# Holding each pair of weight loads until the pair two ahead of it has landed

## The chip, the cores and the metric

One Trainium2 chip; the kernel runs on 8 of its cores at once, four on each of two dies. Each core executes the same program on its own 64 tokens, and the cores exchange nothing. The metric is the device time in microseconds of the slowest core.

Each core has a TensorE (PE in the profile), a VectorE (DVE), a ScalarE (ACT), a GpSimd (POOL), a SyncE (SP) that here only issues transfers, and 16 DMA engines that carry the transfers from HBM. A transfer that SP issues is split over all sixteen DMA engines; each of them adds 1 to the transfer's semaphore when its share is in place, so a full landing is 16.

## The reference, cut to what matters

One transformer-like block for x of 512 tokens by 1024 channels and a memory of 256 tokens, all float32:

```python
h = rms_norm(x, norm_mix_pre)
qa, ka, va, qx, pin, gl = split(h @ w_in)              # w_in: 1024 x 5376
ya = window_attention(qa, ka, va, rel_bias, sinks) @ w_branch_a
yx = memory_attention(qx, mk, mv) @ w_branch_x         # mk, mv = rms_norm(mem) @ w_mem_kv
yp = multiscale_pool(pin, w_pool_map, pool_scale) @ w_branch_p
g  = sigmoid(gl)
x  = x + rms_norm((g0 * ya + g1 * yx + g2 * yp) @ w_out, norm_mix_post)
h  = rms_norm(x, norm_ffn_pre)
f  = (silu(h @ w_ffn_gate) * (h @ w_ffn_up)) @ w_ffn_down   # D_FF = 2816
x  = x + rms_norm(f, norm_ffn_post)
```

With 64 tokens on a core, every core reads all the weights once: 70 pieces of 128 partitions by 2048 float32, 1 MB each, and each piece serves a few matmuls.

## The kernel before

The weights lie in HBM as one array of pieces, in the order in which TensorE uses them. On the chip there are 16 slots of one piece each (`slots`, `SLOTS = 16`); piece p goes to slot p % 16. TensorE adds 1 to `piece_used` after the last matmul that reads a piece.

The order of the loads is written out by hand in `RUNS` (lines 51 to 54): pieces 0 and 1 alone, then 28 pairs (pieces 2 and 3, 4 and 5, up to 56 and 57), each one transfer of 2 MB into two neighbouring slots, then pieces 58 to 66 alone. The last three pieces (67 to 69, `PARTS`) come in nine smaller transfers. `ARRIVAL[p]` gives for each piece the slot whose semaphore tells of its landing and the count to wait for: 16 for each transfer that has used the slot so far.

SP runs the whole load stream (lines 220 to 243), and nothing but it: first x, then the entries of `RUNS` through `load_run`, with the memory rows issued behind pair 2 and the pool map behind pair 4, then the parts, and at the end one of the two stores of the result. The only thing that holds a load back is its slot: from the first reuse of a slot on, `load_run` waits until `piece_used` shows that the piece 16 places earlier is done with (line 223). So SP issues the first 16 pieces at once, and later ones as slots come free.

TensorE waits for a piece in `arrived(p)` with the same `ARRIVAL` entry. Its order of work: kv, pool and query projections (pieces 0 to 6, lines 547 and 534), memory keys and values (7, 8 and 11, 12; lines 588 and 597) and the cross queries (9, 10), gates (13 to 24), the three branch projections (25 to 32), the output projection (33 to 36), eleven FFN chunks of two pieces (37 to 58), and the down projection (59 to 69, line 748), whose last columns are followed by the final norm and the stores. ACT issues three small loads at the start on a queue of its own, and the other store.

Of the kernel before, what the change touches and what calls it, by code (L numbers as in the profile page):

```python
# [52 lines left out]
GROUP, PAIRED = 2, range(2, 58)  # L53
# [3 lines left out]
ARRIVAL = {}  # L57
# [22 lines left out]
def encoder_chunk(nc, x, mem, weights, row, smalls, rel_taps, w_map, out):  # L80
    base = 16512
    at = [base]
    place = {}

    def sb(name, shape, offset=None):
        size = 4 * int(np.prod(shape[1:]))
        if offset is None:
            offset = at[0]
            at[0] += (size + 31) // 32 * 32
        place[name] = offset  # L90
        return nc.alloc_sbuf_tensor_at(name, shape, F32, offset=offset)
# [21 lines left out]
    mask, count, sink = sb("mask", [P, KEYS]), sb("count", [P, POOL_GROUPS, CHUNK]), sb("sink", [P, PAIRS])  # L113
# [30 lines left out]
    with ExitStack() as ctx:  # L144
# [3 lines left out]
        def sem(name):  # L148
            return ctx.enter_context(nc.semaphore(name))
# [8 lines left out]
        slot_in = [sem(f"slot_in{i}") for i in range(SLOTS)]  # L158
# [59 lines left out]

        @block.sync
        def _(sp):  # L220
            def load_run(first, n):
                if first + n > SLOTS:
                    sp.wait_ge(piece_used, first + n - SLOTS)
                at = first % SLOTS
                rows = weights[P * first:P * (first + n), :].rearrange("(p n) c -> p (n c)", n=n)
                sp.dma_start(slots[:, at:at + n, :].rearrange("p n c -> p (n c)"), rows).then_inc(slot_in[at], 16)

            sp.dma_start(x_rows[:, :], x).then_inc(x_in, 16)
            for first, n in RUNS:
                load_run(first, n)  # L230
                if first <= 2 < first + n:
                    sp.dma_start(mem_rows[:, :, :], mem.rearrange("(p m) d -> p m d", m=MT)).then_inc(mem_in, 16)
                if first <= 4 < first + n:
                    sp.dma_start(map_w[:, :, :], w_map.rearrange("p (g d) -> p g d", g=POOL_GROUPS)).then_inc(map_in, 16)
            for p in PARTS:
                sp.wait_ge(piece_used, p - SLOTS + 1)
                for i in range(len(PARTS[p]) - 1):
                    cols = slice(PARTS[p][i], PARTS[p][i + 1])
                    sp.dma_start(raw[p % SLOTS][:, cols], weights[P * p:P * p + P, cols]).then_inc(part_in[p, i], 16)

            sp.wait_ge(result_ready, 1)
            sp.dma_start(out[:, 0:512], x_own[0:CHUNK, :]).then_inc(stored, 16)
            sp.wait_ge(stored, 32)
# [627 lines left out]
```

## Time and profile before

| | |
|---|---|
| median of 3 runs | 238.66 us (237.95 to 239.18) |
| profiled execution, its own time | 238.21 us |
| its span on the slowest core (5) | 236.4 us |
| spans of the 8 cores | 233.3 to 236.4 us |
| mean granted TensorE clock, core by core | 0.976, 0.941, 0.856, 0.858, 0.860, 0.862, 0.857, 0.859 |
| TensorE busy on core 5 | 214.2 us (91%) |
| weight queue, share of the 16 engines' span | 94.1%, 75.37 MB |

The clock is given as a share of 2.4 GHz. The span runs from the first to the last instruction of a core; 1.8 us of the profiled execution's time lie outside it. All rows are of core 5 unless a group says otherwise. "DMA share" is the mean busy share of a core's 16 DMA engines: 1.00 is all sixteen busy all the time (the scale allows a few hundredths over it). The time to landing of a transfer runs from its issue to the last of its sixteen landings, so it includes the time for which it stands in the queue behind others.

### The profile page before, as it was taken

To read this page: it belongs to the slowest core of one execution; us is meant where nothing else is said; L and a number is where in the kernel's file an instruction comes from. 1 tells how busy PE (TensorE), PEld (TensorE's weight loads), DVE (VectorE), ACT (ScalarE), POOL (GpSimd) and SP (SyncE) were. 2 spreads that over 40 slices of the span, in tenths; PEclk is the share of its full clock that TensorE was granted. 3 is DMA by queue.
4 is the path that set the end of the run, shared out by engine and by line. 5 is a ranking of instruction groups with operands and counts; after the bars stand their busy time and mean duration, and the time that the engine had idled before them with its cause. 6 is when DMAs were issued, how large, how long until landed. Compare 5 with 4: busy or idle time off the path is not lost.

```text
span 236.4 us, 2990 instructions; the slowest of 8 cores (233.3 to 236.4 us)
## 1 busy us (share of the span) xinstructions
PE 214.2 (91%) x1319; PEld 120.9 (51%) x1319; DVE 29.9 (13%) x65; ACT 33.6 (14%) x83; POOL 7.7 (3%) x24
## 2 busy tenths in 40 slices
PE   1989999999999999999999969599999999996762
PEld 0368865588754533543333222455555565774541
DVE  0520144001142002000001230300000000000003
ACT  4110400100160112131010000103112112300001
POOL 1000106000000000000000000100000000000000
PEclk9999988888888888888888888668888899999999
DMA  6999999999999999999999999999999999999921
GB/s 196 305 317 353 352 327 335 349 338 349 349 335 344 341 345 344 338 338 349 333 347 338 349 330 349 344 345 335 335 347 330 334 342 341 353 341 320 270 80 44
DMA packets 7806, 75.74 MB, mean 320 GB/s; under 512 B 1137, under 2 KB 1393, under 8 KB 2673
## 3 DMA queue, kind: packets, MB, share of 16 engines
q1 hardware_dynamic: 7424, 75.37, 94.1%
q8 instruction: 10, 0.16, 0.4%
q10 hardware_dynamic: 370, 0.19, 0.3%
q14 instruction: 2, 0.02, 0.0%
HBM read 75.29 MB, written 0.26 MB: 320 GB/s over the span
## 4 chain that ended last, share of the span: by engine, by line
PE 81%; DMA 14%; DVE 3%; ACT 0%; issue 0%; POOL 0%; ACTq 0%; SPq 0%; DVEq 0%
PE z L534 46%; DMA slots<-in_weights 12%; PE u L588 7%; PE s L597 7%; PE z L547 6%; PE t L579 3%; PE s L641 2%; DMA row_in<-in_row 2%; PE u L616 1%; PE s L748 1%; PE u L710 1%; PE s L668 1%; PE t L609 1%; PE s L624 1%; DVE x_own L494 1%; PE t L611 1%
## 5 line engine op out<-in xcount | busy, mean ns | idle before, releaser
L534 PE MATMUL z<-slots,hT 128*64 128x256 f32 x352 | 47.8, 433 | 0.6 <-DVE hT L507 0.6
L534 PE MATMUL z<-slots,xT 128*64 128x512 f32 (+1 forms) x160 | 39.6, 650 | 0.0
L534 PEld LDWEIGHTS z<-slots,hT 128*64 128x64 f32 x352 | 27.4, 155 | 17.5 <-issue 4.0
L748 PE MATMUL s<-slots,fT 128*64 128x128 f32 (+1 forms) x176 | 18.6, 330 | 6.3 <-DMA slots<-in_weights 6.3
L534 PEld LDWEIGHTS z<-slots,xT 128*64 128x64 f32 x160 | 12.4, 156 | 21.8 <-issue 20.3
L748 PEld LDWEIGHTS s<-slots,fT 128*64 128x64 f32 x176 | 12.1, 136 | 11.2 <-issue 5.2
L588 PE MATMUL u<-memT,slots 128*128 128x256 f32 x64 | 17.3, 438 | 0.0
L597 PE MATMUL s<-slots,memT 128*128 128x512 f32 x32 | 17.3, 703 | 0.0
L588 PEld LDWEIGHTS u<-memT,slots 128*128 128x128 f32 x64 | 14.0, 222 | 3.4 <-issue 1.0
L547 PE MATMUL z<-slots,xT 128*128 128x256 f32 x48 | 13.6, 451 | 0.8 <-DVE xT L383 0.8
L547 PEld LDWEIGHTS z<-slots,xT 128*128 128x128 f32 x48 | 10.9, 232 | 3.2 <-DVE xT L383 1.2
L295 ACT ACTIVATE z_rows<-z,x_rstd 128x256 f32<-128x256 f32 x11 | 5.2, 474 | 44.6 <-PE z L534 37.1
L597 PEld LDWEIGHTS s<-slots,memT 128*128 128x128 f32 x32 | 6.9, 222 | 8.9 <-issue 8.9
L514 DVE TENSOR_TENSOR fT<-silu_gate,t 128x128 f32<-128x128 f32 x11 | 3.2, 288 | 50.6 <-ACT silu_gate L359 50.6
L534 PE MATMUL z<-slots,mergedT 128*64 128x512 f32 x32 | 8.6, 702 | 0.8 <-DVE mergedT L489 0.8
L748 PE MATMUL z<-slots,fT 128*64 128x128 f32 x88 | 8.7, 273 | 0.0
L534 PE MATMUL z<-slots,oaT 128*64 128x512 f32 x32 | 8.6, 699 | 0.0
L579 PE MATMUL t<-ident,z_rows 128*128 128x128 f32 x33 | 7.4, 313 | 0.0
L609 PE MATMUL t<-row_in,ones 1*64 1x384 f32 x4 | 2.9, 868 | 5.0 <-DMA row_in<-in_row 5.0
L579 PEld LDWEIGHTS t<-ident,z_rows 128*128 128x128 f32 x33 | 3.8, 147 | 6.5 <-issue 6.2
L748 PEld LDWEIGHTS z<-slots,fT 128*64 128x64 f32 x88 | 5.8, 137 | 0.0
L534 PEld LDWEIGHTS z<-slots,mergedT 128*64 128x64 f32 x32 | 2.5, 156 | 6.1 <-issue 5.0
(142 smaller groups left out, 134.2 us busy)
## 6 DMA issues: line engine op xcount, KB each, us to landing
slots<-in_weights SPq DMA_DIRECT2D x28, 2048.0 KB, 26.0
slots<-in_weights SPq DMA_DIRECT2D x11, 1024.0 KB, 30.1
slots<-in_weights SPq DMA_DIRECT2D x4, 512.0 KB, 29.0
mem_rows<-in_mem SPq DMA_DIRECT2D x1, 1024.0 KB, 20.0
slots<-in_weights SPq DMA_DIRECT2D x3, 256.0 KB, 24.2
x_rows<-in_x SPq DMA_DIRECT2D x1, 512.0 KB, 3.7
map_w<-in_w_map SPq DMA_DIRECT2D x1, 256.0 KB, 25.6
slots<-in_weights SPq DMA_DIRECT2D x2, 128.0 KB, 18.3
```

The lines of the kernel that those rows point to most:

```text
L295: act.activation(rows_of(name)[:, 0:cols], z_of(name)[:, 0:cols], ACT.Copy, scale=scale).then_inc(z_copied, 1)
L494: return dve.scalar_tensor_tensor(out=x_own[:, :], in0=y_rows[:, :], scalar=stats[rstd][:, 0:1], in1=x_own[:, :], op0=ALU.mult, op1=ALU.add)
L514: dve.tensor_tensor(fT[:, 2 * i:2 * i + 2, :], silu_gate[i % 2][:, :, :], up, ALU.mult).then_inc(f_ready, 1)
L534: ins = pe.matmul(dst[CHUNK * b:CHUNK * b + CHUNK, :], rows, w[:, at + size * b:at + size * b + size], start=first, stop=last)
L547: ins = pe.matmul(z_of(name)[:, 0:256], xT[:, k, :], w[:, 256 * k:256 * k + 256], start=(k == 0), stop=(k == KT - 1))
L579: ins = pe.transpose(t_of(name)[:, P * j:P * j + P], rows[:, P * j:P * j + P], ident[:, :])
L588: ins = pe.matmul(u[:, h // 2, N_MEM * (h % 2):N_MEM * (h % 2) + N_MEM], w[:, at:at + P], memT[:, k, :], start=(k == 0), stop=(k == KT - 1))
L597: ins = pe.matmul(s[:, m, :], memT[:, k, P * m:P * m + P], w[:, at:at + 512], start=(k == 0), stop=(k == KT - 1))
L609: pe.matmul(t[0][half, 0:SINKS], ones[:, :], row_in[:, 0:SINKS], start=True, stop=True)
L611: ins = pe.matmul(t[1][half, 0:REL_SPAN + TAPS], ones[:, :], row_in[:, BUCKETS:BUCKETS + REL_SPAN + TAPS], start=True, stop=True)
L641: ins = pe.matmul(s[CHUNK * h:CHUNK * h + CHUNK, g // 16, cols], hot[:, TAPS * g:TAPS * g + CHUNK], taps[:, :, PAIRS * h:PAIRS * h + PAIRS ...
L748: ins = pe.matmul(down_bank(lo, hi)[CHUNK * b:CHUNK * b + CHUNK, :], fT[:, j, :], w[:, at + apart * b:at + apart * b + hi - lo], start=(j ...
```

## The change

A helper `landed(p)` lets SP wait for the semaphore of the transfer that brings piece p, up to its full count. `load_run` calls it ahead of its other wait for each pair from piece 4 on, with the piece four places earlier: pair 6 waits until pair 2 (pieces 2 and 3) has landed on all sixteen engines, pair 8 for pair 4, and so on to pair 56, which waits for pair 52. Pair 4 waits for piece 0. That is 27 waits. Pieces 0 and 1, pair 2, the single pieces 58 to 66 and the parts have no such wait. The waits for the slots stay, and so does the order of the transfers.

```diff
         @block.sync
         def _(sp):
+            def landed(p):
+                at, count = ARRIVAL[p]
+                sp.wait_ge(slot_in[at], count)
+
             def load_run(first, n):
+                if first in PAIRED and first >= 4:
+                    landed(first - 4)
                 if first + n > SLOTS:
                     sp.wait_ge(piece_used, first + n - SLOTS)
                 at = first % SLOTS
```

## Rows read from the trace of the kernel before

**Rows 1.** The page, head and part 2: span; DMA share and rate in 40 slices.

```profile
span 236.4 us, 2990 instructions; the slowest of 8 cores (233.3 to 236.4 us)
...
DMA  6999999999999999999999999999999999999921
GB/s 196 305 317 353 352 327 335 349 338 349 349 335 344 341 345 344 338 338 349 333 347 338 349 330 349 344 345 335 335 347 330 334 342 341 353 341 320 270 80 44
```

**Rows 2.** The view of the cores: span and mean granted clock.

```profile
core 0: 234.2 us, clock 0.976
...
core 5: 236.4 us, clock 0.862
...
die 1 (median of its cores): 234.7 us, clock 0.859
```

**Rows 3.** Busy time by stretch on all cores, two long stretches of cores 4, 5.

```profile
core 4: us, PE busy (x) PEld busy (x) DVE busy (x) ACT busy (x) POOL busy (x), PEclk, DMA share, GB/s
...
60.00:120.00 60.00, 60.00 (x258) 27.63 (x258) 7.03 (x14) 11.92 (x32) 0.00 (x0) 0.81 1.00 343
120.00:180.00 60.00, 54.42 (x290) 24.90 (x288) 7.57 (x15) 6.11 (x15) 1.10 (x2) 0.78 1.00 340
...
core 5: us, PE busy (x) PEld busy (x) DVE busy (x) ACT busy (x) POOL busy (x), PEclk, DMA share, GB/s
...
60.00:120.00 60.00, 60.00 (x256) 27.20 (x256) 7.03 (x14) 12.19 (x32) 0.00 (x0) 0.81 1.00 343
120.00:180.00 60.00, 54.43 (x290) 24.93 (x286) 7.57 (x15) 5.84 (x14) 1.10 (x2) 0.78 1.00 340
```

**Rows 4.** Waits in total: engine, line, releaser; us, times, longest; then SP's.

```profile
PE s L748 <- DMA slots<-in_weights: 6.3, 7, 1.6
...
SPq L226 <- PE z L534: 135.9, 27, 13.1
```

**Rows 5.** The chain that ended last, its end: start, length, what.

```profile
199.58 28.36 DMA slots<-in_weights
227.94 0.04 issue
227.98 0.87 PE s L748 x8
...
232.50 0.75 DVE x_own L494
```

**Rows 6.** Line 239, the nine parts of the last pieces: issues and landings.

```profile
L239 SPq DMA_DIRECT2D slots<-in_weights x9: 602/2444/7786, 191.6 to 216.0; - x9
...
DMA to landing us min/median/max: 14.6/26.1/29.6
```

**Rows 7.** The end of the stream in stretches of 1 us (columns as Rows 3).

```profile
223.00:224.00 1.00, 0.34 (x4) 0.27 (x6) 0.00 (x0) 0.00 (x0) 0.00 (x0) 1.00 0.92 317
224.00:225.00 1.00, 0.75 (x12) 0.43 (x8) 0.00 (x0) 0.00 (x0) 0.00 (x0) 1.00 0.80 300
225.00:226.00 1.00, 0.70 (x9) 0.64 (x11) 0.00 (x0) 0.00 (x0) 0.00 (x0) 1.00 0.46 167
226.00:227.00 1.00, 0.39 (x8) 0.15 (x4) 0.00 (x0) 0.00 (x0) 0.00 (x0) 1.00 0.26 84
227.00:228.00 1.00, 0.02 (x2) 0.02 (x2) 0.00 (x0) 0.00 (x0) 0.00 (x0) 1.00 0.12 46
228.00:229.00 1.00, 1.00 (x14) 0.86 (x16) 0.00 (x0) 0.00 (x0) 0.00 (x0) 1.00 0.10 36
229.00:230.00 1.00, 0.98 (x12) 0.29 (x8) 0.00 (x0) 0.02 (x1) 0.00 (x0) 1.00 0.06 23
230.00:231.00 1.00, 1.00 (x17) 0.82 (x17) 0.42 (x1) 0.80 (x4) 0.00 (x0) 1.00 0.01 2
```

**Rows 8.** DMA issues by line: count, KB each, median us from issue to landing.

```profile
slots<-in_weights SPq DMA_DIRECT2D x28, 2048.0 KB, 26.0
...
x_rows<-in_x SPq DMA_DIRECT2D x1, 512.0 KB, 3.7
...
result<-x_own SPq DMA_DIRECT2D x1, 128.0 KB, 2.4
result<-x_own ACTq DMA_DIRECT2D x1, 128.0 KB, 2.8
```

**Rows 9.** Line 226 alone, the four pairs issued between 88 and 110 us.

```profile
L226 SPq DMA_DIRECT2D slots<-in_weights x4: 328/328/328, 89.3 to 108.3; - x4
...
DMA to landing us min/median/max: 13.7/15.9/16.2
```

**Rows 10.** Busy time in the same stretch, 88 to 110 us (columns as Rows 3).

```profile
88.00:110.00 22.00, 22.00 (x102) 9.52 (x100) 2.15 (x5) 4.43 (x10) 0.00 (x0) 0.81 0.99 337
```

**Rows 11.** The stretch 220 to 222 us, core 4 first, then core 5 (as Rows 3).

```profile
220.00:222.00 2.00, 1.52 (x23) 1.18 (x20) 0.00 (x0) 0.00 (x0) 0.00 (x0) 1.00 1.00 383
...
220.00:222.00 2.00, 1.89 (x26) 1.75 (x28) 0.00 (x0) 0.00 (x0) 0.00 (x0) 1.00 1.07 273
```

**Rows 12.** The pool map: its matmuls' times, its transfer's issue and landing.

```profile
L704 PE MATMUL s<-pool_diff,map_w x8: 241/307/307, 96.1 to 96.9; 128*128 128x64 f32 x8
L234 SPq DMA_DIRECT2D map_w<-in_w_map x1: 440/440/440, 3.7 to 3.7; - x1
...
DMA to landing us min/median/max: 25.6/25.6/25.6
```

## The prediction

> **What bounds the kernel now.** I read the page's slices first: from the second of the 40 slices to the 36th the DMA engines are fully busy, at 305 to 353 GB/s [rows 1]. The busy times by stretch say the same of two cores over two stretches of 60 us: share 1.00, 340 and 343 GB/s [rows 3]. Next the view of the cores. Core 0 had a clock of 0.976 and core 5 of 0.862, of 2.4 GHz, yet their spans are 234.2 and 236.4 us [rows 2]: a faster TensorE brings little. So the stream of weights sets the time, although TensorE is 91% busy. The chain of waits agrees at its end: a load, then 8.5 us of matmuls and norm [rows 5].
>
> The question is when the last of that stream lands. Its last transfer is issued at 216.0 us and is the one with the shortest time to landing, 14.6 us, so it has landed at 230.6 us [rows 6]; the span ends 5.8 us later [rows 1]. The 1 us stretches before it are the rows that matter most. The share is 0.92 until 224 us and then 0.80, 0.46, 0.26, 0.12, 0.10, 0.06 and 0.01 [rows 7]. All sixteen engines have equal work, but the first is through at about 224 us and the last at 230.6 us, a lead of 6.6 us. The shares sum to 1.81 us, so on average an engine ends at 225.8 us, and the laggard is 4.8 us behind that average. This is all that a better balance of the engines could win, and TensorE waits 6.3 us for loads in the down projection, so it could follow [rows 4].
>
> **What the waits do.** A pair is 2.10 MB, at 342 GB/s 6.13 us of stream. The median pair lands 26.0 us after its issue [rows 8], so 26.0 / 6.13 = 4.2 pairs are under way; SP, held by slots alone, has run that far ahead (its waits are for TensorE [rows 4]). The change cuts this to two: the pair two ahead is down, the pair before still comes. The waits therefore do bind.
>
> *On SP* the 27 waits themselves cost nothing that shows: SP does nothing but issue, and the slowest engine still has one whole pair, 6.13 us of work, when the next is issued. What stands behind them is only later transfers. The memory rows go out ahead of the first wait. The pool map is behind it: pair 4 waits for piece 0, which stands first in the stream; the map lands near 29 us, behind pair 4 as before, and is read at 96.1 us [rows 12]. Cover: 67 us. The last parts and the result's store come after the last wait, so they lose nothing if the stream isn't later.
>
> *On the engines* the question is whether the leaders ever run dry. A leader that is S ahead of the laggard has 6.13 - S of work left when SP is released. The refill takes the fixed part of a transfer: the store of 128 KB lands in 2.4 us, beside another of 128 KB; both together are 0.26 MB, 0.8 us, which leaves 1.6 us. The load of x, 512 KB in 3.7 us, of which 1.5 us are bytes at 342 GB/s, leaves 2.2 us [rows 8]. So leaders idle once S exceeds 6.13 less 1.6 to 2.2, that is 3.9 to 4.5 us; I take 4.2. The trace shows the lead only at the end, 6.6 us after 222 us of stream, 0.030 us for each us if it grows evenly; the limit would be met from about 140 us on. From there to pair 56 the lead is held near 4.2 instead of about 5.4 us.
>
> *After pair 56* nothing holds the leaders. Two pairs, nine single pieces and the three in parts are then to come: 16 pieces at 3.07 us, 49 us. At 0.030 the lead grows by up to 1.5 us again, to 5.7; if it grows less, as a lead that has levelled off would, it stays at 4.2. I take 5.0, that is 1.6 us or 24% less than 6.6.
>
> *What that is worth* has two ends. If the leaders' lost turns all go to laggards, the stream's average end stays at 225.8 us and the laggard's distance falls by 24% of 4.8: 1.15 us. If a laggard only goes as much quicker as the trace shows an engine go when others yield, it is less: at 220 to 222 us core 4 reached 383 GB/s at full share while core 5 fell to 273, against 343 each in the long stretch [rows 3, 11]. That is 12% more for each engine of core 4. Leaders that idle 1.6 us then give 0.12 x 1.6 = 0.2 us, and if the neighbouring core's do so too, 0.4 us. The ends are 0.2 and 1.15; I take 0.7, the middle, since both rows are equally near to the case. The 383 and 273 sum to 656, the long stretch to 686, so what one core gives up does reach another.
>
> The Trainium skill, "HBM Reference", section Specifications, says that the two cores of a domain share its bandwidth and that each gets about 358 GB/s with both streaming. The trace's 343 beside 343, and 383 beside 273, agree. By it nothing is lost to the chip when leaders pause, and the upper end, 1.15 us, would be the sum.
>
> So the forecast: 238.66 - 0.7 = 238.0 us. In the profiled execution's own terms, 238.21 - 0.7 = 237.5; it lies 0.45 under the median, inside the spread of the runs. Its own range is 237.4 to 238.9.
>
> **The rivals.** *Levelling works better (faster).* If the engines take turns at lagging, a pause of the leaders also spares those that would lag later, and the lead neither exceeds 4.2 us nor grows again at the end: 36% of 4.8 is 1.7 us. With the freed bandwidth of the neighbour's leaders more is possible, but core 5 is only 1.7 us behind the middle core of its die [rows 2], and the cores nearer to the middle have less lead to lose. I price it at 1.7 to 2.5 us, 236.5 us. For it: 4.8 us are there. Against it: two pairs of freedom are nearly as much as the lead itself.
>
> *The refill starves the stream (slower).* If leaders idle together at every pair, the sixteen engines can't use what the HBM gives, and an engine that paused may be the laggard a little later, with its pause lost. The trace has a stretch that is nearly the changed kernel: from 89 to 108 us slots were late, and four pairs were issued only 13.7 to 16.2 us, 2.2 to 2.6 pairs, before they landed [rows 9]. There the share was 0.99 and the rate 337 GB/s [rows 10], against 340 to 343 [rows 3]: 1.8% less than the higher. If that is the price of a short queue and holds from about 95 us to 225 us, it is 0.018 x 130 = 2.3 us: 241.0 us. It decides if the lead reaches 4.2 us already early and afresh at each pair. For it: the lower rate. Against it: a share of 0.99 is no starved stream, and stretches of 2 us differ by more.
>
> The Trainium skill, "DMA: Bandwidth & Descriptors", section Anatomy of one DMA, puts a fixed cost of about 2.0 us on each DMA; with nothing else queued 27 of them would be 54 us, an estimate. The 1.6 and 2.2 us above agree with the figure, and rows 10 show that with the pair before still under way it is hidden.
>
> *The waits don't bind.* Where slots come later than the landings, as from 89 to 108 us, the change does nothing: 238.7 us. Against it: the median of 26.0 us.
>
> **How the numbers follow.** Forecast 0.50, levelling 0.25, starving 0.20, no effect 0.05. About 0.5%, 1.2 us, is what a measurement of this kernel can tell from no change. Faster by more is the levelling rival and the edge of the forecast, 0.27; slower by more is the starving rival, 0.20; the rest, 0.53, is within. The range reaches down to 236.4, the levelling rival's price, and up to 239.9, where starvation costs half of its price, so that some 0.1 is left out above and 0.1 below.
>
> **What would show it.** In the changed kernel the median time to landing of the pairs falls from 26.0 to 12 to 14 us, and SP waits at the new line for loads. Share and rate between 60 and 180 us tell levelling from starving: 0.98 or more and 340 GB/s for the former, under 335 for the latter. The 1 us stretches at the end should fall from full to nothing in about 5 us instead of 6.6, and TensorE's wait for loads at line 748 by some 0.7 us. I am wrong if the end falls off as slowly as before, or if the share between 100 and 180 us is clearly under 1.

## The result, and the profile after

The changed kernel took 244.1 us (median of six runs, 241.07 to 245.81) beside 238.73 us for the kernel before (237.95 to 239.19). Some of its runs were disturbed, which the ratio leaves out: 1.0165, 95% interval 1.0124 to 1.0206, or 3.9 us slower. The forecast was 238.0 us, its range ended at 239.9, and slower had a chance of 0.20. The profiled execution took 242.98 us, against 238.21 before.

The page's head, its slices of DMA share and rate, the shares of the chain that ended last and two rows of its DMA issues:

```profile
span 241.2 us, 3011 instructions; the slowest of 8 cores (235.8 to 241.2 us)
...
DMA  5999999999999999999999999999999999999961
GB/s 140 304 303 338 351 326 332 337 326 337 329 326 338 310 345 307 340 312 348 293 315 321 332 319 318 334 332 342 332 318 340 337 326 333 360 326 369 296 227 43
...
DMA 93%; PE 4%; SPq 1%; DVE 0%; issue 0%; ACT 0%; DVEq 0%
...
slots<-in_weights SPq DMA_DIRECT2D x28, 2048.0 KB, 12.9
slots<-in_weights SPq DMA_DIRECT2D x11, 1024.0 KB, 22.2
```

SP's waits in the same profile (line 234 is the issue in `load_run`):

```profile
SPq L234 <- DMA slots<-in_weights: 171.2, 27, 9.6
```

The waits do what they say: 27 of them, and a pair now lands 12.9 us after its issue, where it took 26.0 [rows 8]. The DMA share is as full as before [rows 1], but the rate is not. Busy time by stretch of core 3, now the slowest, and of core 5, the slowest before (columns as Rows 3):

```profile
core 3: us, PE busy (x) PEld busy (x) DVE busy (x) ACT busy (x) POOL busy (x), PEclk, DMA share, GB/s
60.00:120.00 60.00, 57.24 (x272) 23.89 (x266) 9.10 (x17) 11.20 (x31) 0.00 (x0) 1.00 1.00 326
120.00:180.00 60.00, 45.48 (x274) 23.21 (x276) 5.86 (x13) 6.50 (x16) 1.10 (x2) 0.86 0.99 325
198.00:218.00 20.00, 16.77 (x164) 11.71 (x166) 0.87 (x3) 3.06 (x7) 0.00 (x0) 0.91 0.99 340
...
core 5: us, PE busy (x) PEld busy (x) DVE busy (x) ACT busy (x) POOL busy (x), PEclk, DMA share, GB/s
60.00:120.00 60.00, 60.00 (x257) 27.03 (x257) 7.02 (x14) 12.19 (x32) 0.00 (x0) 0.81 1.00 335
120.00:180.00 60.00, 54.73 (x290) 24.49 (x288) 7.57 (x15) 5.85 (x14) 1.10 (x2) 0.78 1.00 340
198.00:218.00 20.00, 20.00 (x192) 13.91 (x190) 0.87 (x3) 3.05 (x7) 0.00 (x0) 0.81 1.00 346
```

Where the waits rule, core 3 gets 325 and 326 GB/s and core 5 335 and 340, instead of 340 to 343 [rows 3]; from 198 us on, when only single pieces without the wait come, 340 and 346. Over the eight cores the stretch from 60 to 185 us has 326 to 340 GB/s, a mean of 334.6, where the kernel before has 341 to 344, a mean of 342.5: 2.3% of 125 us, 2.9 us. The slowest core pays most of all: core 3 had 344 GB/s there before and has 326 now, 5% or 6.5 us. The cores do not pay alike. In this trace the die with a mean granted clock of 0.93 between 60 and 185 us has 326 to 336 GB/s, and the one at 0.78 to 0.80 has 336 to 340; in the trace of e11, the same kernel again, it is the other die that stands at 0.92 to 0.93, with 329 to 332 beside 335 to 341. These are two traces, and why it is so is not shown.

The end of the stream on core 3, in stretches of 1 us, and its nine last parts:

```profile
231.00:232.00 1.00, 0.79 (x11) 0.74 (x12) 0.00 (x0) 0.00 (x0) 0.00 (x0) 1.00 1.04 391
232.00:233.00 1.00, 0.89 (x12) 0.50 (x10) 0.00 (x0) 0.00 (x0) 0.00 (x0) 1.00 0.81 289
233.00:234.00 1.00, 1.00 (x18) 0.67 (x14) 0.00 (x0) 0.00 (x0) 0.00 (x0) 1.00 0.34 117
234.00:235.00 1.00, 1.00 (x16) 0.63 (x12) 0.08 (x1) 0.48 (x2) 0.00 (x0) 1.00 0.06 23
235.00:236.00 1.00, 1.00 (x15) 0.77 (x9) 0.70 (x3) 0.74 (x4) 0.00 (x0) 1.00 0.00 0
```

```profile
L247 SPq DMA_DIRECT2D slots<-in_weights x9: 632/2501/8197, 197.2 to 221.7; - x9
...
DMA to landing us min/median/max: 13.3/25.0/30.1
```

This answers to [rows 6, 7]. The engines do end closer together: full until 232 us, empty at 221.7 + 13.3 = 235.0 us, a lead of 3 us instead of 6.6. After 232 us the shares sum to 1.21, so the average engine ends at 233.2 and the last 1.8 us behind it, instead of 4.8. The lead fell further than I said, yet the last landing came 4.4 us later than before, because the average moved back by 7.4 us.

These two figures compare different cores, and x, which is loaded ahead of every wait, already took 5.2 us to land here and 3.7 before [rows 8]. The eight cores together tell more. The trace holds sixteen landings for each transfer, one for each engine. Those of the last part give, as means over the cores, a lead of 5.3 us before and 3.2 now, the average engine's end at 226.0 and 230.2 us, and the last landing at 228.9 and 232.1 us. So the average engine ends 4.3 us later. Only 1.1 of this is the shorter distance to the last engine; by the other 3.2 us the last engine itself is later. The laggards were slowed, not spared. TensorE's wait for loads in the down projection, which was to fall by some 0.7 us, rose from 6.3 [rows 4] to 7.8:

```profile
PE s L756 <- DMA slots<-in_weights: 7.8, 7, 1.4
```

### The profile page after: what moved, and what is told of

Same layout as the page of the kernel before. It is cut to its first block, busy times and chain, and to the rows that moved or that the text cites. A ratio compares the mean times of both kernels' runs of the same rounds, so it can differ in the third digit from the quotient of the medians.

```text
span 241.2 us, 3011 instructions; the slowest of 8 cores (235.8 to 241.2 us)
## 1 busy us (share of the span) xinstructions
PE 196.1 (81%) x1319; PEld 113.0 (47%) x1319; DVE 29.9 (12%) x65; ACT 33.7 (14%) x83; POOL 7.7 (3%) x24
## 4 chain that ended last, share of the span: by engine, by line
DMA 93%; PE 4%; SPq 1%; DVE 0%; issue 0%; ACT 0%; DVEq 0%
DMA slots<-in_weights 93%; PE z L542 2%; PE s L756 1%; SPq L247 1%; PE u L786 0%; DVE x_own L502 0%; PE z L756 0%; SPq L236 0%; ACT f_total L383 0%; DVE f_rstd L528 0%; DVEq L501 0%
## 5 line engine op out<-in xcount | busy, mean ns | idle before, releaser
L542 PE MATMUL z<-slots,hT 128*64 128x256 f32 x352 | 48.4, 437 | 12.3 <-DMA slots<-in_weights 12.2
L542 PE MATMUL z<-slots,xT 128*64 128x512 f32 (+1 forms) x160 | 32.6, 554 | 0.0
L542 PEld LDWEIGHTS z<-slots,xT 128*64 128x64 f32 x160 | 10.9, 137 | 17.3 <-issue 16.1
L596 PE MATMUL u<-memT,slots 128*128 128x256 f32 x64 | 14.2, 381 | 0.0
L605 PE MATMUL s<-slots,memT 128*128 128x512 f32 x32 | 14.2, 595 | 0.0
L555 PE MATMUL z<-slots,xT 128*128 128x256 f32 x48 | 12.6, 427 | 0.8 <-DVE xT L391 0.8
L596 PEld LDWEIGHTS u<-memT,slots 128*128 128x128 f32 x64 | 12.0, 190 | 2.4 <-issue 0.8
L605 PEld LDWEIGHTS s<-slots,memT 128*128 128x128 f32 x32 | 5.9, 190 | 7.1 <-issue 7.1
L542 PE MATMUL z<-slots,oaT 128*64 128x512 f32 x32 | 7.0, 592 | 0.0
L542 PE MATMUL z<-slots,opT 128*64 128x512 f32 x16 | 3.8, 598 | 2.7 <-DMA slots<-in_weights 2.7
## 6 DMA issues: line engine op xcount, KB each, us to landing
slots<-in_weights SPq DMA_DIRECT2D x28, 2048.0 KB, 12.9
```

Source lines behind the costliest of these rows:

```text
L542: ins = pe.matmul(dst[CHUNK * b:CHUNK * b + CHUNK, :], rows, w[:, at + size * b:at + size * b + size], start=first, stop=last)
L555: ins = pe.matmul(z_of(name)[:, 0:256], xT[:, k, :], w[:, 256 * k:256 * k + 256], start=(k == 0), stop=(k == KT - 1))
L596: ins = pe.matmul(u[:, h // 2, N_MEM * (h % 2):N_MEM * (h % 2) + N_MEM], w[:, at:at + P], memT[:, k, :], start=(k == 0), stop=(k == KT - 1))
L605: ins = pe.matmul(s[:, m, :], memT[:, k, P * m:P * m + P], w[:, at:at + 512], start=(k == 0), stop=(k == KT - 1))
```

## The experiments

The theory with which I went in, R: SP is released when the slowest engine lands, the leaders are then near the end of what is queued for them, and what they lose at the hand-over is not given back. The rivals: S, 4 MB under way is too little for the HBM; L, engines that the waits keep in step collide; V, what the prediction had assumed, that a shorter lead is worth something. Ratios are against the kernel before on the same chip.

**e1, the wait one pair further back.**

```diff
-                if first in PAIRED and first >= 4:
-                    landed(first - 4)
+                if first in PAIRED and first >= 6:
+                    landed(first - 6)
```

> The wait goes one pair further back: each pair from 6 on waits for the landing of the pair three ahead, so the slowest engine still has two pairs (12.3 us) when the next is issued and a leader with the 6.6 us lead of the kernel before still has over 5 us. Theory R (leaders reach the end of their queue while the next pair is only being set up): the loss is gone, 238 to 239.5 us, and 60 to 185 us run at 340 to 344 GB/s on every core. Rival L (engines that are kept in step collide in the HBM, whatever the queue): a lead of up to some 10 us is now allowed, so they aren't in step either, 238 to 239.5 us. Rival S (too few bytes under way for the HBM): 6 MB instead of 4 gives back a part, 240 to 241 us.

239.69 us, ratio 1.0006 (0.9977 to 1.0036). The rates between 60 and 185 us are 340 to 343 GB/s on the eight cores, and the median pair lands after 18.7 us. One more pair in the queue and the loss is gone. This fits R and L and speaks against S as more than a small part.

**e2, the wait one pair nearer.**

```diff
-                    landed(first - 4)
+                    landed(first - 2)
```

> The suspected cost made large: each pair from 4 on waits for the pair just ahead of it, so every engine, the slowest too, runs dry for a refill at each of 27 pairs. Theory R: at least the fixed 1.6 to 2.2 us of rows 8 at each pair on the slowest engine, 27 x 1.6 to 27 x 2.2 = 43 to 59 us, so 280 to 300 us, with a DMA share near 0.75 between 60 and 185 us and a rate near 260 GB/s. Rival L: engines are in step as closely as they can be, but with the waits long they collide less; it gives no number of its own here. Rival S: 2 MB under way, much slower as well.

295.98 us, ratio 1.2352 (1.2243 to 1.2461). Its slowest core between 60 and 185 us, and the landings of the 15 pairs issued there:

```profile
60.00:185.00 125.00, 93.56 (x390) 37.22 (x388) 12.45 (x25) 14.53 (x38) 1.10 (x2) 0.85 0.70 257
```

```profile
DMA to landing us min/median/max: 7.5/8.1/9.3
```

The price is (295.98 - 239.59) / 27 = 2.09 us a pair, inside the 1.6 to 2.2 that the prediction had worked out from rows 8. Here the DMA share does show the gap, 0.70. The Trainium skill, "DMA: Bandwidth & Descriptors", section Anatomy of one DMA, has about 2.0 us of fixed cost for a DMA that GpSimd issues. I had taken it for any DMA. The run, with transfers that SP issues, is near it at 2.09.

**e3 and e4, single pieces with a wait four pieces back, and their control without it.**

```diff
-GROUP, PAIRED = 2, range(2, 58)
+GROUP, PAIRED = 1, range(2, 58)
```

e3 is this line in the changed kernel, e4 in the kernel before.

> The same 4 MB under way at each issue, in finer steps: all pieces are single transfers of 1 MB, and each of pieces 4 to 57 waits for the piece four ahead. At the release the slowest engine still has three pieces, 9.2 us, so a leader runs dry only with a lead over 9.2 less 1.6 to 2.2, about 7.2 us. Theory R: the waits hardly bite, within 1 us of the same kernel of single transfers without waits, and 60 to 185 us at 340 GB/s or more. Rival S: as slow as the changed kernel, 242 to 243 us, since the bytes under way are the same. Rival L: the lead is not held below about 7 us, so as R.

> The control for the single transfers with waits: the kernel before with all pieces as single transfers of 1 MB and no new wait. Twice as many transfers on the stream; SP issues each in some 0.4 us against 3.1 us of bytes, so all theories expect 238 to 240 us and the stream at 340 GB/s.

239.90 us, ratio 1.0015 (0.9982 to 1.0049), and for the control 239.97 us, 1.0017 (0.9988 to 1.0046). Both run at 337 to 340 GB/s between 60 and 185 us. The 4 MB under way right after a release are those of the changed kernel, so S falls.

**e5 and e6, the wait on the first 13 pairs alone, and on the last 14.**

```diff
-                if first in PAIRED and first >= 4:
+                if first in PAIRED and 4 <= first < 30:    # e5
+                if first in PAIRED and first >= 30:        # e6
```

> The changed kernel's wait on pairs 4 to 28 alone (13 of the 27 waits). Theory R (a wait two pairs ahead makes leaders run dry at the hand-over to each new pair, from the first pairs on): 13/27 of the changed kernel's loss of 1.65%, so a ratio near 1.008, some 241 us; the rate is below 340 GB/s up to about 105 us and back at 341 to 344 from 115 to 185 us, though the engines start that stretch in step. Rival L (engines in step collide): the rate stays low beyond 115 us and recovers only as the lead grows, a ratio over 1.010. The reckoning of the prediction (the limit is met from about 140 us on): no loss, ratio 1.000.

> The changed kernel's wait on pairs 30 to 56 alone (14 of the 27). Theory R: 14/27 of the loss, ratio near 1.009, the same as for the early half within its interval, since a shorter lead at the end is worth nothing if the slowest engine goes no quicker. Rival V (a shorter lead at the end is worth 0.7 to 1.7 us, as the prediction had it): the late half ends with the engines as close together as the changed kernel and pays half, so it is at least 0.7 us quicker than the early half, and about as quick as the kernel before.

e5: 240.87 us, ratio 1.0057 (1.0026 to 1.0088). e6: 243.88 us, ratio 1.0104 (1.0045 to 1.0163). Core 0 of e5, then of e6, the slowest of each:

```profile
60.00:105.00 45.00, 45.00 (x206) 19.62 (x204) 5.42 (x13) 11.16 (x31) 0.00 (x0) 1.00 1.00 332
115.00:185.00 70.00, 57.31 (x328) 28.11 (x328) 7.44 (x16) 7.12 (x18) 1.10 (x2) 0.78 1.00 339
```

```profile
60.00:105.00 45.00, 45.00 (x206) 19.60 (x204) 5.15 (x13) 11.16 (x31) 0.00 (x0) 1.00 1.00 337
115.00:185.00 70.00, 50.48 (x324) 25.38 (x322) 7.44 (x16) 7.12 (x18) 1.10 (x2) 0.90 0.99 327
```

The rate is low where the waits are and recovers where they aren't. In e5 all cores have 331 to 338 GB/s up to 105 us and 339 to 344 from 115 us on, although their engines are then still close together: between 110 and 130 us the sixteen landings of the median transfer lie 3.3 to 5.0 us apart, core by core, and 2.6 to 4.7 in the changed kernel. That speaks against L in its wide form. The two halves add up to the whole, 0.57% and 1.04% against 1.65%, though the interval of e6 is wide. The late half is not the quicker one, as V wanted, and the early half costs something, which by the prediction's reckoning it should not.

**e7, the wait on the last four pairs alone.**

```diff
-                if first in PAIRED and first >= 4:
+                if first in PAIRED and first >= 50:
```

> The wait on pairs 50 to 56 alone (4 of the 27): the leaders are drawn back once, near the end. Theory R: 4/27 of the loss, 0.6 us, and nothing back: ratio 1.000 to 1.004. Rival V: the lead at the end is cut by 1.6 to 2.4 us for next to no price, 0.7 to 1.7 us quicker than the kernel before, ratio 0.993 to 0.998.

241.24 us, ratio 1.0070 (1.0030 to 1.0109). SP's wait for landings and the slowest core, 7, before and during its four waits:

```profile
SPq L234 <- DMA slots<-in_weights: 47.8, 4, 29.3
```

```profile
115.00:160.00 45.00, 35.85 (x208) 17.02 (x206) 6.31 (x13) 5.20 (x12) 1.10 (x2) 0.81 1.00 341
160.00:185.00 25.00, 16.89 (x128) 9.63 (x126) 1.15 (x4) 1.92 (x6) 0.00 (x0) 0.87 0.98 323
```

Both theories missed. V gets no support: drawing the leaders back once, late, makes the kernel 1.7 us slower, not quicker. R had 0.6 us from four waits at the same price each. The price does not go by the number of waits. I read it as the price of the lead that is taken away, which no run varies alone: here the grown lead had to go within four pairs, the share fell to 0.95 to 1.00 on the eight cores, and the rate from 160 to 185 us to a mean of 327 GB/s, against 340 in the kernel before; that is 1.0 us in these 25 us alone.

**e8, single pieces with the wait three pieces back.**

```diff
-GROUP, PAIRED = 2, range(2, 58)
+GROUP, PAIRED = 1, range(2, 58)
-                    landed(first - 4)
+                    landed(first - 3)
```

> All pieces single transfers of 1 MB as in the control before, each of pieces 4 to 57 waiting for the piece three ahead. At each release the slowest engine has two pieces, 6.1 us, as it has in the changed kernel, so leaders run dry with the same lead, but a release now brings only 1 MB and there are 54 of them. Theory R: the loss is back, against the control of single transfers 1.5 to 3%, and the rate between 60 and 185 us falls from 338 to below 334 GB/s. If what counts is the number of releases alone, 54 x 0.15 = 8 us, 248 us. If the price of the changed kernel came from transfers of 2 MB and not from the 6.1 us left at the release: no loss, 240 us.

240.14 us, ratio 1.0021 (1.0002 to 1.0041). R missed: the slowest engine has the same 6.1 us left at a release as in the changed kernel, and the 54 waits do bind (157.6 us of SP's time on core 4), but against the control, 1.0017, there is no loss that can be told. The rates from 60 to 185 us, 333 to 339 GB/s with a mean of 335.5 against 338.1, are a little lower. So 6.1 us are enough where a release brings 1 MB and not enough where it brings 2 MB. A lead is taken away here too: between 170 and 190 us the landings of a transfer lie 4.8 us apart in the control, as a mean over the cores, and 2.8 here, where the changed kernel went from 6.1 to 3.3. So a lead that is taken away has no fixed price.

**e9, e10 and e11, rows 20 KB apart instead of 16 KB.** In a pair, the 16 KB of one partition lie in HBM directly behind those of the partition before it; here 4 KB stay unused between them. e9 is the kernel before so laid out, e10 the changed kernel, e11 the changed kernel as it is, on the same chip.

```diff
+PITCH = {2: 2 * PIECE + 1024, 1: PIECE}
...
-                rows = weights[P * first:P * (first + n), :].rearrange("(p n) c -> p (n c)", n=n)
+                rows = bass.AP(weights.tensor, weights.offset + STARTS[first], [[PITCH[n], P], [1, n * PIECE]])
```

> The kernel before with 4 KB of unused space behind the 16 KB that each partition has of a pair in HBM, so that neighbouring rows start 20 KB apart instead of 16 KB; the bytes read are the same. The control for the next run. All theories: 238 to 240.5 us, 340 GB/s or more between 60 and 185 us.

> The changed kernel with the same spacing. Rival L in its narrow form (engines that are released together ask for rows 16 KB apart at the same moments and meet in the same part of the HBM): with rows 20 KB apart at least half of the loss is gone, a ratio under 1.009 against the kernel before, and the rate from 60 to 185 us is back over 339 GB/s. Theory R (leaders at the end of their queue): the spacing changes nothing, ratio 1.013 to 1.020, 335 GB/s.

> The changed kernel itself beside the two above, so that the spacing is compared on one chip: ratio 1.013 to 1.020 by all theories.

e9: 240.05 us, ratio 1.0010 (0.9975 to 1.0045). e10: 240.89 us, ratio 1.0052 (1.0026 to 1.0079). e11: 243.88 us, ratio 1.0186 (1.0094 to 1.0277). Three quarters of the loss are gone with the spacing, (1.86 - 0.52) / 1.86 = 0.72, and at least half is what L had asked for. Its rate L missed: it asked for over 339 GB/s between 60 and 185 us, and e10 has 336 to 339, a mean of 337.5. And the control has changed too. The end of the stream on the slowest core of e9, in stretches of 1 us:

```profile
227.00:228.00 1.00, 0.89 (x12) 0.79 (x12) 0.00 (x0) 0.00 (x0) 0.00 (x0) 1.00 0.99 363
228.00:229.00 1.00, 0.91 (x8) 0.44 (x6) 0.00 (x0) 0.00 (x0) 0.00 (x0) 0.76 0.59 215
229.00:230.00 1.00, 1.00 (x12) 0.98 (x10) 0.00 (x0) 0.00 (x0) 0.00 (x0) 0.50 0.27 96
230.00:231.00 1.00, 1.00 (x8) 0.59 (x6) 0.00 (x0) 0.00 (x0) 0.00 (x0) 0.50 0.05 18
231.00:232.00 1.00, 1.00 (x10) 0.66 (x8) 0.00 (x0) 0.16 (x1) 0.00 (x0) 0.54 0.00 0
```

Without any new wait its engines end within some 3 us. In the kernel before the share stood at 0.12, 0.10 and 0.06, one or two engines of sixteen, for the last 3 us [rows 7]; here it falls steadily. So with rows 20 KB apart no engine lags much, and waits for the slowest have less lead to take away. The run tells two readings apart less well than I meant: fewer collisions, or no laggard. Hence the last one.

**e12, the wait one pair ahead, with rows 20 KB apart** (`landed(first - 2)` in e10).

> The kernel that waits one pair ahead, with rows 20 KB apart. There all sixteen engines start each pair together and run dry behind it, so the refill is the same as in the run one pair ahead, and only the collisions of engines in step can differ. Rival L (the loss of the changed kernel is collisions of rows 16 KB apart): at least the changed kernel's 0.15 us at each of 27 pairs is saved, 4 us or more, so under 292 us. Theory R (the loss comes from the one engine that lags steadily, for which the others stop at each pair; the spacing helped in the run before because no engine lags there): within 2 us of the 296 us without the spacing, since nobody lags by more than the pause anyway.

297.98 us, ratio 1.2446 (1.2351 to 1.2541), beside 295.98 us and 1.2352 (1.2243 to 1.2461) with rows 16 KB apart. Here all engines set off together at every pair, and the spacing saves nothing. So the price of a wait one pair ahead is not collisions of rows 16 KB apart. For the changed kernel it proves less: the DMA share between 60 and 185 us is 0.67 on the slowest core of e12, so this is no full stream, and in a full one rows 16 KB apart may still meet. That the changed kernel pays for its laggards, and not for collisions, is the likelier reading and not shown.

## Why the prediction was wrong, point by point

*What bounds the kernel*: right. The end followed the last landing in both kernels, 5.8 and 6.2 us behind it.

*The waits bind, and leave two pairs under way*: right, 12.9 us to landing for the 12 to 14 forecast. SP's other transfers lost nothing that shows.

*The lead gets shorter*: right in kind, and stronger: 3 us at the end for the 5.0 I took.

*What that is worth*, priced at 0.2 to 1.15 us, is the step that failed. I took the leaders' lead for time lost, which the laggards would get back if the leaders paused. The landings show the opposite: with the lead 2.1 us shorter, the last engine itself ends 3.2 us later, as means over the cores, and the kernel takes 3.9 us more. In e6 and e7, too, leaders that are drawn back late win nothing, and the kernel is 1.0% and 0.7% slower. A laggard hardly gains even when the others are through: from 224 to 230 us the rates of [rows 7] sum to 656 and the shares to 1.80, which is 22.8 GB/s for a busy engine, beside 343 / 16 = 21.4 in the long stretch. The 12% of my lower end came from 383 GB/s on core 4 beside 273 on core 5, stretches that are each counted from the core's own start; that they fell together is not shown. Both ends of the term had the wrong sign, and nothing in it allowed for a loss.

*From when the limit is met*, 140 us, failed as well: e5 loses 0.57% from pairs 4 to 28, all before that time. The fixed 1.6 to 2.2 us were right (2.09 in e2). But I let the lead grow evenly from nothing and took the one value of 4.2 us for all engines and pairs as a sharp limit. Nor does the trace show the lead only at the end, as I wrote: the landings of each transfer have it. On core 5 of the kernel before it is 4.1 us at 92 us, 4.9 at 99, and 6.5 at 156, from where it hardly grows; 4.2 is passed near 100 us.

*The rival that came nearest* is starving, at 0.20 and 241.0 us. Its row was a good guide: 337 against 343 GB/s in a stretch with a short queue, 1.8%; the changed kernel has 2.3% less between 60 and 185 us. Its price of 2.3 us was low against 3.9; the slowest core loses more than the mean. I set it aside since a share of 0.99 seemed no starved stream. The changed kernel has 0.99 to 1.00 at 334.6 GB/s: a full share is no proof of a full rate. By that share its mechanism, leaders that idle at every pair, is not what the trace shows. Neither of the two signs by which I was to be wrong appeared: the end fell off faster than before, and the share stayed full. Only the rate told. Of the 0.20 I left half outside the range, and the result lies there.

What the runs leave is this. The cost comes with a wait for all sixteen engines that leaves one transfer of 2 MB behind it; it is gone with one transfer more (e1), it cannot be told with steps of 1 MB (e3, e8), and it is smaller with rows 20 KB apart, where the engines drift apart less (e9, e10). Why is open. R wants leaders at the end of their queue. In the changed kernel the lead between 80 and 100 us is 2.7 to 3.9 us, core by core, by the landings of the median transfer. That leaves a leader 2.2 to 3.4 of its 6.13 us at a release, no less than the 1.6 to 2.2 of the refill, and yet the rate from 60 to 105 us is 334 GB/s as a mean over the cores, against 342.5 before. Nor is there one engine that lags everywhere: in the last part of the kernel before, the last two engines of core 5 land 1.5 and 1.8 us behind the engine ahead of each, while on core 0 the sixteen spread over 5.7 us with no gap above 1.0. What the traces do show is that the packets themselves take longer while the waits rule: between 60 and 185 us one of 16 KB takes 764 ns in the kernel before and 780 in the changed one, as means over the cores, 759 and 800 on core 3. No run here separates why.

The Trainium skill, "DMA: Bandwidth & Descriptors", section iDMA fabric, says, within an explanation that it marks as unconfirmed, that a bulk load runs at the pace of its slowest engine. The traces agree in that a transfer's last landing comes up to 6.6 us behind its first in the last part of the kernel before; in the changed kernel the slowest engines themselves ended later.

Waiting for some of the sixteen landings instead of all was not tried. No kernel of these beats the kernel before; e1 and e9 equal it within their intervals.

## What to carry to other kernels

When a wait is to hold a stream of loads back, count what the slowest engine still has queued at the release and take a further transfer: here the loss was 23.5% with none behind, 1.65% with one of 2 MB, and nothing with two. DMA engines that end apart are not by that a loss that waits can win back: here the early ones were held and the late ones ended later still. So look at the rate in GB/s, not at the share, and price the pause before the gain. If engines drift apart, the layout in HBM can draw them together at no loss that could be told, though here it won no time either (e9).

## What was not expected of the hardware

The distance of the rows in HBM matters for how far the engines of a core drift apart. With 16 KB the slowest core's engines ended 6.6 us apart [rows 6, 7], with 20 KB some 3 us; by the landings of the last part the eight cores have 3.8 to 6.6 us and 2.4 to 4.4. The rate between 60 and 185 us is 338 to 342 GB/s with 20 KB (mean 339.5) against 341 to 344. And four waits late in the stream cost 1.7 us in e7, more than a like share of the 27.
